# Turned head outputs of differential attention: from a bank of their own to free columns of score banks

**Trace summary.** One profiled execution on the slowest core, in us unless ns is written; L12 is line 12 of the kernel. 1 busy time (PEld: TensorE's weight loads), 2 busy tenths in 40 slices (PEclk: granted clock), 3 DMA queues, 4 the chain that ended last, 5 costly groups with the idle time before them and its releaser, 6 DMA issues.

```text
span 2203.7 us, 35646 instructions; the slowest of 8 cores (2186.4 to 2203.7 us)
## 1 busy us (share of the span) xinstructions
PE 2051.9 (93%) x11568; PEld 971.6 (44%) x11568; DVE 1239.1 (56%) x1907; ACT 1125.8 (51%) x1642; POOL 578.2 (26%) x510
## 2 busy tenths in 40 slices
PE   5889999999999999999998898999998999999994
PEld 1334444444444434444444444555643444444442
DVE  3666666662368732797144665443437975179804
ACT  2655555554445543444434465668966554344421
POOL 2221111111234320453040211112123533045303
PEclk8999999999999999999999999999999999999997
DMA  8613121223224453454481000002060445435432
GB/s 179 127 13 46 20 39 20 39 40 67 77 59 85 76 84 62 87 115 75 78 138 56 1 1 1 2 2 40 2 182 10 73 81 91 72 77 115 84 62 94
DMA packets 70258, 141.76 MB, mean 64 GB/s; under 512 B 3136, under 2 KB 30528, under 8 KB 70080
## 3 DMA queue, kind: packets, MB, share of 16 engines
q0 software_dynamic: 47696, 94.51, 27.2%
q1 hardware_dynamic: 22384, 44.96, 6.6%
HBM read 217.19 MB, written 16.78 MB: 106 GB/s over the span
## 4 chain that ended last, share of the span: by engine, by line
PE 82%; DVE 5%; DMA 4%; issue 3%; ACT 2%; POOL 2%; DVEq 0%; POOLq 0%; ACTq 0%; SPq 0%
PE psum L1035 25%; PE psum L1044 13%; PE psum L713 7%; PE psum L1550 5%; PE psum L344 4%; PE psum L351 4%; PE psum L332 4%; PE psum L1520 4%; PE psum L1490 2%; PE psum L1484 2%; PE psum L1476 2%; DMA wvg<-a_w_in 2%; PE psum L995 1%; PE psum L387 1%; DMA wu<-w_up 1%
## 5 line engine op out<-in xcount | busy, mean ns | idle before, releaser
L1035 PE MATMUL psum<-xnh,wu 128*128 128x512 bf16 x2816 | 611.8, 380 | 6.0 <-DMA wu<-w_up 6.0
L1035 PEld LDWEIGHTS psum<-xnh,wu 128*128 128x128 bf16 x2816 | 275.9, 98 | 340.8 <-issue 11.1
L1044 PE MATMUL psum<-mT,wd 128*128 128x512 bf16 x1408 | 317.6, 382 | 2.4 <-DMA wd<-w_down 2.4
L1642 ACT ACTIVATE pT<-psum 128x1024 bf16<-128x1024 f32 (+1 forms) x288 | 265.9, 985 | 63.0 <-PE psum L1520 39.7
L1130 ACT ACTIVATE acc<-psum,small 128x1022 f32<-128x1022 f32 (+1 forms) x176 | 211.5, 1203 | 119.8 <-PE psum L1035 97.3
L1219 DVE SCALAR_TENSOR_TENSOR acc<-psum,small,acc 128x1023 f32<-128x1023 f32 x176 | 225.5, 1281 | 78.7 <-ACT acc L1130 69.2
L978 POOL TENSOR_TENSOR mT<-sgf,acc 128x1024 bf16<-128x1024 bf16 x88 | 194.1, 2206 | 279.4 <-DVE acc L1222 277.2
L1222 DVE SCALAR_TENSOR_TENSOR acc<-psum,small,acc 128x1022 f32<-128x1022 f32 x176 | 225.6, 1282 | 18.7 <-DVE acc L1219 0.5
L1044 PEld LDWEIGHTS psum<-mT,wd 128*128 128x128 bf16 x1408 | 138.2, 98 | 170.9 <-issue 8.6
L1550 PE MATMUL psum<-vaug,pT 128*128 128x129 bf16 x2112 | 173.4, 223 | 1.9 <-DVE accs L1717 1.5
L1145 ACT ACTIVATE hbf<-psum,small 128x512 f32<-128x512 f32 x64 | 44.0, 687 | 221.6 <-PE psum L1044 221.6
(11 more groups left out here) (156 smaller groups left out, 2580.9 us busy)
## 6 DMA issues: line engine op xcount, KB each, us to landing
wu<-w_up POOLq DMA_DIRECT2D x88, 512.0 KB, 6.2
wd<-w_down POOLq DMA_DIRECT2D x32, 704.0 KB, 6.3
xs<-xT SPq DMA_DIRECT2D x8, 2048.0 KB, 10.9
wvg<-a_w_in POOLq DMA_DIRECT2D x8, 1024.0 KB, 17.4
x_spill<-x SPq DMA_DIRECT2D x4, 2048.0 KB, 14.7
x<-x_spill SPq DMA_DIRECT2D x4, 2048.0 KB, 24.3
wqk<-a_w_in POOLq DMA_DIRECT2D x8, 512.0 KB, 8.0
wout<-a_w_out POOLq DMA_DIRECT2D x2, 2048.0 KB, 18.0
```

What stands on the lines that cost most here:

```text
L1035: m = pe.matmul(PS(bb + rr), lhsT=self.wu[ws][:, kc, j * 128:(j + 1) * 128], rhs=self.xnh[:, kc, rr * 512:(rr + 1) * 512], start=(kc == 0) ...
L1044: m = pe.matmul(PS(self.dbank(i)), lhsT=self.wd[dc % 2][:, k, :], rhs=self.mT[:, k, rr * 512:(rr + 1) * 512], start=(k == 0), stop=(k == 21))
L1642: act.activation(out=pT[i % 3][:, :, c0:512], in_=psum[:, i % 2 * 1024:i % 2 * 1024 + 1024].rearrange("p (a b) -> p a b", a=2)[:, :, c0:51 ...
```

**Old kernel.**

- time, median of three: 2214.97 us (2202.44 to 2222.84)
- the profiled execution: its own time: 2205.61 us
- the profiled execution: span of its slowest core: 2203.7 us
- busy in that span: TensorE: 2051.9 us (93%)
- VectorE: 1239.1 us (56%)
- ScalarE: 1125.8 us (51%)
- GpSimd: 578.2 us (26%)
- TensorE's share of the chain that ended last: 82%

**Reference program.**

```python
def diff_attention(xn, k_sh, v_sh, w_q, lam_params, subln_g, w_out, lambda_init):
    # xn: (B,S,D); k_sh: (B,S,H,2,d); v_sh: (B,S,H,2d); H = 8, d = 64, S = 2048
    q = (xn @ w_q).reshape(B, S, H, 2, d) * (d ** -0.5)
...
        s = jnp.einsum('bqhcd,bkhcd->bhcqk', qb, k_sh).astype(jnp.float32)
        s = jnp.where(kpos[None, :] <= qpos[:, None], s, -jnp.inf)
        p = jax.nn.softmax(s, axis=-1)
        a = p[:, :, 0] - lam * p[:, :, 1]
        return jnp.einsum('bhqk,bkhe->bqhe', a.astype(v_sh.dtype), v_sh)
...
    o = rms_norm(o, subln_g) * (1.0 - lambda_init)
    return o.reshape(B, S, H * 2 * d) @ w_out
```

**Change tried.** Every unit of the first three ranges looks for a host: the first diagonal step `kb == 4r + 1` of those ranges that comes at least eight steps after the unit's end and is not yet taken. Units 0 to 20 find one. Their four transposes follow the host's scores, in the unused columns 0 to 127 of its two banks (256 bf16 columns each), and ScalarE copies them to `oT` right after the host's exponentials; the scores two steps later wait for that copy too. Units 21 to 23 find none and are turned in bank 7 in the last range, as are the units of that range. Two semaphores are also merged into one (`t_den`).

```diff
+    HOST = {}
+    for i, n in END.items():
+        host = [k for k, (r, h, kb) in enumerate(STEPS) if kb == 4 * r + 1 and r < 3 and k >= i + 8 and k not in HOST]
+        if host:
+            HOST[host[0]] = n
-    TURN = {i + (5, 7, 7, 9)[UNITS[n][0]]: n for i, n in END.items()}
+    TURN = {}
+    for i, n in END.items():
+        if n not in HOST.values():
+            TURN[max([i + 9, FIRST[3] + 9] + [k + 2 for k in TURN])] = n
...
+    t_oTa = ev("t_oTa", HOST.values())
...
+    def was_turned(eng, u):
+        host = [i for i, n in HOST.items() if n == u]
+        if host:
+            eng.wait_ge(t_st.sem, t_st[host[0]])
+        else:
+            eng.wait_ge(t_tr.sem, t_tr[u])
...
 # in TensorE's scores(i)
             if i >= 2:
                 pe.wait_ge(t_p.sem, t_p[i - 2])
+                if i - 2 in HOST:
+                    pe.wait_ge(t_oTa.sem, t_oTa[HOST[i - 2]])
...
+            if i in HOST:
+                u = HOST[i]
+                pe.wait_ge(t_on.sem, t_on[u])
+                for q in range(4):
+                    mm = pe.transpose(PS(i % 2 * 2 + q // 2).bitcast(BF16)[:, q % 2 * 128:(q % 2 + 1) * 128], onb[u % 3][:, q, :], ident_bf)
             mm.then_inc(*t_st.inc(i))
...
 # in ScalarE's B_act
+        def turned(i):
+            r, h = UNITS[HOST[i]]
+            act.wait_ge(b_lam.sem, b_lam["gsub"])
+            act.mul(out=oT[r][:, h, :].rearrange("p (a b) -> p a b", a=2),
+                    in_=psum[:, i % 2 * 1024:i % 2 * 1024 + 1024].bitcast(BF16).rearrange("p (a b) -> p a b", a=2)[:, :, 0:256], mul=gsub).then_inc(*t_oTa.inc(HOST[i]))
...
             if i + 2 < NSTEP:
                 weights(i + 2)
+                if i + 2 in HOST:
+                    turned(i + 2)
...
 # in VectorE's normed(u)
             if u >= 3:
-                dve.wait_ge(t_tr.sem, t_tr[u - 3])
+                was_turned(dve, u - 3)
```

More of the change, by code:

```diff
@@ L1368, in build @@
     t_acc = ev("t_acc", [(u, i) for u in NU for i in range(3)])
-    t_rcp = ev("t_rcp", NU)
-    t_r1n = ev("t_r1n", NU)
+    t_den = ev("t_den", [(u, k) for u in NU for k in ("rcp", "r1n")])
     t_of = ev("t_of", NU)
@@ L1377, in build @@
     t_on = ev("t_on", NU)
-    t_tr = ev("t_tr", NU)
-    t_oT = ev("t_oT", NU)
+    t_tr = ev("t_tr", [u for u in NU if u not in HOST.values()])
+    t_oT = ev("t_oT", [u for u in NU if u not in HOST.values()])
+    t_oTa = ev("t_oTa", HOST.values())
     def evicted(eng, k):
@@ L1428, in B_pool @@
                 u = END[i]
-                pool.wait_ge(t_r1n.sem, t_r1n[u])
+                pool.wait_ge(t_den.sem, t_den[u, "r1n"])
                 if u > 0:
@@ L1718, in take_accs @@
             dve.wait_ge(t_acc.sem, t_acc[u, 2])
-            dve.reciprocal(out=rcp, in_=accs[:, :, :, 128]).then_inc(*t_rcp.inc(u))
-            dve.wait_ge(t_rcp.sem, t_rcp[u])
-            dve.tensor_scalar(out=r1n, in0=rcp[:, :, 1], scalar1=neglam, scalar2=None, op0=ALU.mult).then_inc(*t_r1n.inc(u))
+            dve.reciprocal(out=rcp, in_=accs[:, :, :, 128]).then_inc(*t_den.inc((u, "rcp")))
+            dve.wait_ge(t_den.sem, t_den[u, "rcp"])
+            dve.tensor_scalar(out=r1n, in0=rcp[:, :, 1], scalar1=neglam, scalar2=None, op0=ALU.mult).then_inc(*t_den.inc((u, "r1n")))
         def first_map(u):
@@ L1783, in At_end @@
         eng.wait_ge(t_oT.sem, t_oT.total)
+        eng.wait_ge(t_oTa.sem, t_oTa.total)
     C = Post("c", hbb, sqc, rstd_c, 4, 8)
@@ L1803, in C_pe @@
         pe.wait_ge(t_oT.sem, t_oT[last - 1])
+        pe.wait_ge(t_oTa.sem, t_oTa.total)
         for r in RNG:
```

**Forecast.** TensorE was taken to set the pace in the first three ranges' attention steps, ScalarE in the last. 19.8 us of waits less 1 and 5 gave some 14 us gained, 2215 to 2201 us, range 2187 to 2214.

**Outcome.** The edit saved 1.2% of the run time.

The changed kernel takes 2185.99 us (median of four) against 2212.06 us before; the ratio is 0.9884, 95% interval 0.9838 to 0.9929, a gain of 16 to 36 us. One of the four executions took 2487.37 us, with four cores at a granted clock of 0.83 to 0.84; the ratio leaves it out.

A forecast was written before the change was run, and what follows sets the result against it.

The forecast's parts named there:

- TensorE's work stays: Attention steps of the first three ranges: the same four transposes per head and range; only waits are taken away.
- the projections' waits for bank 7: Projections sharing bank 7 with turned heads wait until VectorE empties it: 14.0 us over 14 waits, to go.
- the transposes' waits for their head: Transposes waited 5.8 us for the normalised head; issued later, they were to keep 1 us of it.
- ScalarE's new copies are mostly hidden: 21 copies on ScalarE, 597 ns each, 12.5 us; first range covered by projections, about 5 us charged in second and third.
- the size of the waits, 19.8 us: Waits on TensorE's path that go: 14.0 us of projections for bank 7 plus 5.8 us of transposes for the head.
- what is given back, 6 us: Taken off the 19.8 us: 1 us of head waits kept, about 5 us for 16 hosts in second and third ranges.
- VectorE's relief: VectorE sheds 21 copies of 482 ns, but was said not to bind; no gain was counted.
- The rival: Each of 21 hosts holds both score banks: 29 us against 19.8, about 2224 us; slower by over 1%: chance 0.04.

**Why the prediction had the direction and missed the size.**

**The outcome.** The kernel became 1.16% faster (0.71 to 1.62%): 2185.99 us, where 2201 was forecast and 2187 to 2214 was the range. The attention steps, from the first exponential to the end of the last, went from 436.1 to 415.3 us, 20.8 us less and 19 to 23 on every core. The cause is that TensorE no longer waits around the turns of heads (a turn is the four transposes of a finished head): 26.8 us that it lost there are gone. Taken alone, the 20.8 us would have given 2191 us, inside the range; the other 5 of the 26 us between the medians are within the interval, in parts of the program that weren't changed and that differ by some 4 us either way between the two traces, and their cause is open. The forecast also started from 2215, the median of three executions, where four give 2212.

**Right: what goes and what stays.** The forecast said that TensorE's work stays, that the projections' waits for bank 7 and the transposes' waits for their head go, and that ScalarE's new copies are mostly hidden. The trace after shows just that: busy TensorE within 2 us, no wait left at either place, 1.9 us of waits for ScalarE.

**Wrong: the size of the waits, 19.8 us.** This is the step that failed. That term was read off the list of waits, as idle time behind the modelled end of the last matmul. Measured from the start of one matmul to the start of the next, less the distance where nothing waits, the same places lost 9.7 us ahead of the transposes, all of which went, and the projections 25.2 us, of which 8.1 remain: 26.8 us went. On the core of the page, 21 listed waits at turns and behind them make 20.4 us of idle time but 23.8 us of distance, 0.16 us more each: the transpose or values matmul ahead of such a wait is drawn 0.22 us long, while in a stream the next one starts after 0.056. Another 2.4 us were waits too short to be listed. The transposes before, 1180 to 1600 us, with the drawn length of one (218 ns) and the waits for their heads:

```profile
L1593 PE MATMUL psum<-cmat,onb 128*128 128x128 bf16 x120 | 11.5, 218 | 6.9 <-DVE onb L1752 5.8 <-issue 0.6
```

The Trainium skill, TensorE: Matmul & The Clock Gate, section "Part 2: What happens when you issue a matmul", says that the drain of one matmul overlaps the fill of the next, so that one in a stream costs less than one alone. By that the starts agree, 0.22 - 0.056 = 0.16 us for each stream that is broken, as far as the modelled end can be taken.

**Wrong: what is given back, 6 us.** The forecast kept 1 us of the waits for the head and charged 0.3 us to each of 16 hosts. Nothing is left of the first; the scores lose 2.4 us and the values 1.2 us more than before. ScalarE's copy is longer than was taken (0.683 against 0.597 us), yet it stands right behind the exponentials of the host and mostly beside a projection or the values of another step. The two errors had the same sign: 19.8 - 6 = 14 was forecast, 26.8 - 3.6 = 23.2 is what the starts show.

**Not the cause: VectorE's relief, or the merged semaphores.** With ScalarE emptying bank 7 in VectorE's place and the semaphores merged as in the change, the attention steps took 435.1 us, 1.0 less than before. But which engine empties a score bank matters: with VectorE copying out of it, the steps took 423.4 us instead of 415.3, since the scores two steps on waited longer.

**Not the cause: the granted clock.** Within the attention steps it fell to 0.5, the 1.2 GHz level, for 3.4 to 13.7 us before (median of the cores 10.2) and for 10.2 us on every core after. It bears on the smaller differences: a stretch of 3.4 us at that level made a range 1.2 to 1.9 us longer, where cores with and without one can be compared in one trace. With VectorE copying out of the score banks, such a stretch began on five of the eight cores within 2 us of a wait of 2.3 us for that copy, and their steps took 423.3 to 424.9 us; on the other three the same wait had no such stretch behind it, and they took 420.9 to 422.4. So of the 8 us that ScalarE is better there, some 1 to 2 go with the clock.

**How much is the bank, and how much the place.** With the turns only moved to late passes and kept in bank 7, the steps took 430.0 us; with the five of the first range moved off the passes in which another head ends, 426.5. So place alone gave 9.6 of the 20.8 us in the better of the two arrangements that were run; a still better one is not ruled out. In it, 2.4 of the 9.6 us are in the last range, where TensorE before waited 2.5 us for the last head of the third range and ScalarE stood idle as long. The rest came only when the turns left bank 7. Out of bank 7, the distance from a head's end no longer mattered: with hosts 10 to 17 steps behind the end (mostly 10 or 13) instead of 20 to 32 in the second and third range, the steps took 415.5 us. The forecast counted place and bank as one sum and was not led wrong by it.

**The rival did not come.** The forecast's way to a slower kernel, about 2224 us, had each host hold both banks for 1.4 us, 29 us in all. With the turns of 21 heads left out altogether, the steps took 409.8 us: the turns cost 5.5 us after the change, 4.6 of them the transposes' own time.

**What to carry to other kernels.**

A small job that shares a PSUM bank with a stream of matmuls can cost far more than its own time: here the turns, 55 ns for a transpose and 482 ns for a copy, broke the stream for some 27 us. Look for columns that are free in a bank whose reader is going to visit it anyway, and let that same engine carry the result off, in its own order; here that was worth 6 to 8 us over another engine. When waits of a pipelined engine are added up, measure from start to start, since the idle time in this profile left out 0.16 us at each break.

**What was not expected of the hardware.**

ScalarE's copy of 128x512 bf16 out of PSUM into bf16 took 683 ns (686 where it emptied bank 7 instead), while it reads 128x512 float32 into bf16 in 598. The type does not make the difference. Two more rows of the trace after, over the whole program:

```profile
L496 ACT COPY yT<-psum 128x512 bf16<-128x512 bf16 x64 | 37.2, 582 | 6.4 <-PE psum L445 6.4
...
L1145 ACT ACTIVATE hbf<-psum,small 128x512 f32<-128x512 f32 x64 | 44.1, 689 | 220.2 <-PE psum L1044 220.2
```

Where the factor is read from a tile (`small`, one number for each partition), a copy took 683 ns from bf16 and 689 from float32 (into float32); with no factor or a constant one, 582 from bf16 and 581 to 598 from float32. So the factor goes with some 100 ns, and half the bytes were not faster. A row with the same operands, 687 ns in the trace before too, would have been nearer for the forecast than the 597 ns that it took. VectorE's copy of the same bf16 block, with the same factor, took 480 to 484 ns.
